# A hybrid decoder step on one core: values one slot behind their transposes, two banks and a ring of four for turned weights, one burst of projections a slot, and page values with the pages as the moving operand

## The chip, the cores and the metric

The program runs on one NeuronCore of a Trainium2 chip. Its metric is the device time of one execution in microseconds. The core has five engines that matter here: TensorE (PE, with PEld for its weight loads), VectorE (DVE), ScalarE (ACT), GpSimd (POOL) and SyncE (SP, which issues all DMAs). Each works through its own list of instructions in order and waits for the others at semaphores only.

## The reference

One step of a one-layer decoder: a prompt of 1024 new tokens behind 16 meta tokens, and 8 running sequences with one new token each and 2048 past positions in a paged cache.

```
n = rms_norm(x, g_mix)
q, k, v, xr, gr, gates = split(n @ w_in)              # 16 heads, 4 kv heads, 64 wide
# stick-breaking attention, per head:
z   = q @ k.T / 8 + bias                              # masked to keys before the query
w   = exp(log_sigmoid(z) + reverse_cumsum of log_sigmoid(-z) over later keys)
att = w @ v                                           # prompt: own keys; samples: 16 pages of 128 keys
xc   = causal_dwconv(xr)                              # 4 taps
hseq = rg_lru(xc)                                     # two 64x64-block gates, then a scan
x = x + (sigmoid(gate_a) * att + sigmoid(gate_b) * hseq * gelu(gr)) @ w_out
x = x + (gelu(ua) * ub) @ w_down                      # ua, ub: ConvFFN of rms_norm(x)
```

## The kernel before, in words

Five phases follow one another: `phase_qkv`, `phase_mix`, `phase_out`, `phase_ffn`, `phase_last`. The change touches `phase_mix` alone. Projections are made in three products of high and low parts (`project_part`, L87), 350 columns at a time.

`phase_mix` makes eight turns `i` (KT), one for each 128 channels, that is two heads (`a`), and turn `i` also does the paged attention of running sequence `i`, all 16 heads. A turn has 17 slots. A slot `s` takes one block of 64 queries, in the order of `BLOCK_ORDER` (11, 5, 12, 4, ..., 10, 6), which alternates long and short rows of keys (16 to 1040 of them). A block passes through a pipeline:

- TensorE `scores(i, s)`: q times k into the bank array `p_z` (L1151), mask added (L1158). `scores(i, s + 1)` is issued in slot `s`.
- ScalarE slot `s`: `score_out` copies the scores twice (L891, L892), `weights(s - 2)` takes the exponential of a finished argument (L897), then Exp and Ln of the softplus (L928, L929). VectorE slot `s`: `positive`, `summing` (the scan, L995) and `argument` (L1001) of block `s - 1`.
- TensorE slot `s`, with `v = s - LAG = s - 3`: `turn(v, n)` transposes the weights of up to four key blocks into the one bank `p_wt` (L1171); VectorE `turn_out` copies them to `w_t` (L974, ring of two); `values(v, n)` multiplies them with the values into `p_av` (L1186). VectorE `values_out` takes `p_av` away (L981). A block has one to three such groups `n`; all are numbered through by `group_of`, 27 a turn.

Beside this a slot of TensorE does a 17th of the turn's projections: `PLACES[s]` holds three short bursts of pieces (mostly two), for the bank pair `p_proj`. ScalarE copies each finished chunk out (L942), and the chunk after the next may begin. Chunks `rg` and `ig` (L1238) are single small products, and stand in slots 12 to 16. The order of TensorE's slot is: turn 0, burst, `decode`, values 0, turn 1, burst, values 1, turn 2, scores of the next slot, burst, values 2.

`decode(i, s)` is the paged part. Slots 0 to 7 transpose the key page pair `s` into `p_kt` (L1209), ScalarE copies it to `b_k_t` (L914, in its own slot `s`, before the chain below), and slots 1 to 8 multiply it with q (L1198). VectorE and ScalarE form the weights in slots 8 to 11. `V_STEPS` then multiplies the value pages, two steps in each of slots 12 to 15 (L1224): the page is the stationary operand and the weights of 8 heads are the moving one. Pages lie in a ring of two buffers. SP's `load_pages(i, j)` waits until step `j - 2` is through (`page_used`); `PAGES_AT` says in which slot of SP's loop it stands: keys `j = s + 2` in slots 0 to 7, values 10 to 15 in slots 12 to 14.

The gates of the last turn (class `Branch`) are worked off in the next: in slot 0 ScalarE runs a chain of table loads, Gelu, Tanh, Sqrt and Ln over 1050 columns (L605, L628), `act_gates` to `act_roots`, and VectorE follows in `late(0)` at the end of its slot 0.

SP at a turn's start: q for slots 0 and 1, page pairs 0 and 1, then (once the last scores of the old turn are through) the keys `k_in` (L798), further q. In its slot 2, behind page pair 4, it waits for the last `values` of the old turn and issues the four loads of `v_in` and `v_odd` (L820 to L826). `scores(0)` waits for `k_in`, `values(0)` for all four value loads.

## Time and profile before

| what | us |
|---|---|
| runs of the kernel before, median of 3 | 2318.98 |
| lowest and highest | 2315.67, 2320.23 |
| the profiled execution, its own time | 2312.59 |
| its span, first to last instruction | 2310.9 |
| TensorE busy in the span | 2027.3 (88%) |
| VectorE, ScalarE, GpSimd busy | 1216.0, 936.3, 330.4 |
| mean granted TensorE clock | 0.934 |
| mix phase | 216 to 1297 |

All durations below come from the one profiled execution. Its `scores(0)` of turns 0 to 7 start at 226.2, 342.2, 480.1, 614.8, 750.8, 884.5, 1020.2 and 1153.9 us. The clock share is 1 for 2.4 GHz and 0.5 for 1.2 GHz. In a timeline a row merges neighbouring instructions of one line; its length runs from the first start to the last end, ends overlap the next row's start, and the bracket gives the engine's idle time ahead of it and what ended that.

### The profile page before, as it was taken

The page shows a single profiled execution, that of the slowest core. Times are in us where ns is not written, and L with a number is a line of the kernel's source. Part 1 is how long each engine was busy: PE and PEld are TensorE (multiplying, and loading weights), DVE is VectorE, ACT ScalarE, POOL GpSimd, SP SyncE. Part 2 cuts the span into 40 slices and gives each one's busy share as a digit, 9 for nine tenths or more (in the row PEclk, how much of TensorE's full clock was granted, in tenths as well). Part 3 has the DMA queues.
Part 4 walks back from the last instruction along what each step waited for, and adds up shares of the span by engine and source line. Part 5 has one row for each costly group of instructions (what it writes and reads, how often), then busy time and mean ns, then how long its engine had stood idle before and what let it go on. Part 6 is the DMA issues. An engine that isn't in the chain of part 4 may idle for free. (4 is left out here: it accounts for less than half of the span.)

```text
span 2310.9 us, 42010 instructions
## 1 busy us (share of the span) xinstructions
PE 2027.3 (88%) x14708; PEld 1825.2 (79%) x14708; DVE 1216.0 (53%) x2023; ACT 936.3 (41%) x1498; POOL 330.4 (14%) x150
## 2 busy tenths in 40 slices
PE   4996998979898897989989598899999999999986
PEld 3896876767677686767778476799999999999985
DVE  6100645647465664747566634455545555455555
ACT  4111656565655756566475612222211222112213
POOL 4121100000010000001000300322212222122210
PEclk9998988989889898989989799899999999999998
DMA  3233322131322213132221221111111111111104
GB/s 118 87 89 90 83 66 63 48 82 47 85 64 57 72 48 83 47 84 65 63 66 51 77 95 73 45 55 46 40 33 54 45 45 36 36 54 45 45 19 162
DMA packets 206433, 148.23 MB, mean 64 GB/s; under 512 B 66485, under 2 KB 194550, under 8 KB 206228
## 3 DMA queue, kind: packets, MB, share of 16 engines
q1 hardware_dynamic: 206254, 145.99, 21.8%
q8 instruction: 94, 1.54, 0.3%
q14 instruction: 85, 0.70, 0.1%
HBM read 128.57 MB, written 17.61 MB: 63 GB/s over the span
## 5 line engine op out<-in xcount | busy, mean ns | idle before, releaser
L87 PE MATMUL d_p_up<-n_hi,d_w_hi 128*128 128x350 f32 x1056 | 343.7, 325 | 14.0 <-POOL d_w_lo L1563 7.7
L87 PE MATMUL d_p_up<-n_lo,d_w_hi 128*128 128x350 f32 x1056 | 342.8, 325 | 0.0
L87 PE MATMUL d_p_up<-n_hi,d_w_lo 128*128 128x350 f32 x1056 | 342.6, 324 | 0.0
L1710 DVE TENSOR_TENSOR mix<-mix,d_p_down 128x350 f32<-128x350 f32 x264 | 137.3, 520 | 320.7 <-PE d_p_down L1757 320.7
L87 PE MATMUL b_p_proj<-n_hi,b_w_hi 128*128 128x350 f32 x768 | 304.8, 397 | 0.0
L1607 ACT ACTIVATE d_up<-d_p_up 128x350 f32<-128x350 f32 x132 | 60.8, 462 | 499.5 <-PE d_p_up L87 499.5
L87 PE MATMUL b_p_proj<-n_lo,b_w_hi 128*128 128x350 f32 x768 | 260.9, 340 | 0.0
L87 PE MATMUL b_p_proj<-n_hi,b_w_lo 128*128 128x350 f32 x768 | 260.4, 339 | 0.0
L974 DVE COPY b_w_t<-b_p_wt 128x512 f32<-128x512 f32 (+5 forms) x216 | 119.2, 552 | 246.0 <-PE b_p_wt L1171 245.1
L852 POOL TENSOR_TENSOR b_w_lo<-w_raw,b_w_hi 128x1024 fp32r<-128x1024 f32 x33 | 82.5, 2501 | 960.1 <-ACT b_w_hi L868 960.1
L87 PEld LDWEIGHTS d_p_up<-n_hi,d_w_hi 128*128 128x128 f32 x1056 | 200.6, 190 | 15.0 <-POOL d_w_lo L1563 8.1
L87 PEld LDWEIGHTS d_p_up<-n_hi,d_w_lo 128*128 128x128 f32 x1056 | 200.6, 190 | 0.0
L87 PEld LDWEIGHTS d_p_up<-n_lo,d_w_hi 128*128 128x128 f32 x1056 | 200.4, 190 | 0.0
L1563 POOL TENSOR_TENSOR d_w_lo<-w_raw,d_w_hi 128x1024 fp32r<-128x1024 f32 x45 | 114.3, 2550 | 516.5 <-ACT d_w_hi L1593 516.5
L87 PEld LDWEIGHTS b_p_proj<-n_hi,b_w_hi 128*128 128x128 f32 x768 | 155.6, 203 | 39.6 <-issue 29.5
L1757 PE MATMUL d_p_down<-d_a_hi,d_wd_hi 128*128 128x350 f32 x480 | 157.9, 329 | 23.7 <-DVE d_a_lo L1701 23.7
L995 DVE TENSOR_TENSOR_SCAN b_sums<-b_sums 128x720 f32<-128x720 f32 (+16 forms) x136 | 169.7, 1247 | 13.7 <-ACT b_sums L929 13.6
L891 ACT ACTIVATE b_sums<-b_p_z,b_bias 128x720 f32<-128x720 f32 (+16 forms) x136 | 94.6, 696 | 160.3 <-PE b_p_z L1158 160.2
L1186 PE MATMUL b_p_av<-b_w_t,b_v_in 128*64 128x64 f32 (+1 forms) x1440 | 83.6, 251 | 84.6 <-DVE b_w_t L974 84.2
L87 PEld LDWEIGHTS b_p_proj<-n_lo,b_w_hi 128*128 128x128 f32 x768 | 156.5, 204 | 1.7
L1757 PE MATMUL d_p_down<-d_a_hi,d_wd_lo 128*128 128x350 f32 x480 | 157.1, 327 | 0.0
L1757 PE MATMUL d_p_down<-d_a_lo,d_wd_hi 128*128 128x350 f32 x480 | 156.5, 326 | 0.0
(241 smaller groups left out, 4138.1 us busy)
## 6 DMA issues: line engine op xcount, KB each, us to landing
w_raw<-in_w_in SPq DMA_DIRECT2D x45, 512.0 KB, 4.5
w_raw<-in_w_up SPq DMA_DIRECT2D x45, 512.0 KB, 3.7
b_page<-in_cache_k SPq DMA_DIRECT2D x128, 128.0 KB, 2.1
b_page<-in_cache_v SPq DMA_DIRECT2D x128, 128.0 KB, 2.1
w_raw<-in_w_down SPq DMA_DIRECT2D x22, 512.0 KB, 3.2
b_q_in<-q_scr SPq DMA_DIRECT2D x272, 32.0 KB, 2.2
q_scr<-a_q_stage SPq DMA_DIRECT2D x16, 260.0 KB, 3.4
b_k_in<-k_scr SPq DMA_DIRECT2D x16, 260.0 KB, 4.0
```

What stands on the lines that cost most here:

```text
L87: last = pe.matmul(out, w[:, k, :], x[:, k, col:col + CW], start=(k == 0 and w is w_hi and x is x_hi), stop=(k == KT - 1 and w is w_lo))
L852: pool.tensor_tensor(w_lo[:, slot, :, :], w_raw[:, slot, :, :], w_hi[:, slot, :, :].bitcast(F32), ALU.subtract).then_inc(w_lo_ready, 1)
L891: own.mark(act.activation(so, pz, ACT.Abs, bias=bias[:, 0:1]))
L974: dve.tensor_copy(w_t[0:rows, at, 0:here, :], p_wt[0:rows, 0:here, :]).then_inc(wt_out, 1)
L995: dve.tensor_tensor_scan(pos[:, ::-1], so[:, ::-1], pos[:, ::-1], 0.0, ALU.add, ALU.add)\
L1186: last = pe.matmul(p_av[HD * a:HD * (a + 1), 0:QB], v[0:size, m, :], w_t[0:size, at, r, QB * a:QB * (a + 1)], start=(n == 0 and r == 0), s ...
L1563: pool.tensor_tensor(w_lo[:, slot, :, :], w_raw[:, raw, :, :], w_hi[:, slot, :, :].bitcast(F32), ALU.subtract).then_inc(lo_ready, 1)
L1607: act.activation(up[:, u % 2, CW * c:CW * (c + 1)], p_up[:, n % 2, 0:CW], ACT.Copy).then_inc(up_out, 1)
L1710: dve.tensor_tensor(to, to, p_down[:, n % 4, 0:CW], ALU.add).then_inc(down_out, 1)
L1757: last = pe.matmul(p_down[:, n % 4, 0:CW], w[:, k, P * tile:P * (tile + 1)], a[:, k, CW * c:CW * (c + 1)], start=(k == 0 and w is wd_hi an ...
```

## The change

- TensorE does `values(v - 1)`, all groups, at the start of slot `s`, then `turn(v, 0)` and `turn(v, 1)`, all projection pieces of the slot in one burst, `turn(v, 2)`, `decode`, and the scores of the next slot. `p_wt` has two banks, `w_t` a ring of four groups (`W_T_AT`).
- Page values: the weights of 16 heads, with 16 columns of zeros beside them, are stationary, the page's 256 columns move. Page half `m` writes the partitions from `32 * (m % 4)`; the four partial sums are copied by VectorE (`decode_sum_out`) and added and sorted to heads by small products with `pick` in slot 1 of the next turn (`pick_heads`), and `decode_values_out` copies the result in VectorE's slot 2.
- `V_STEPS` and value pages 10 to 15 stand one slot later, and so do the samples' softplus (slot 10), their sum (11) and exponential (12). ScalarE copies key page pair `s - 1` in slot `s`, behind `score_out(s)`. SP issues the value loads in its slot 3 (`LAG`).
- The scores take two banks and 16 columns of `p_kt`; `p_av`, `p_pick` and the samples' scores `p_zd` share a bank, and so `decode` in slots 1 to 8 waits for `av_out`.

```diff
+W_T_AT = (0, 1, 2, 3, 0, 1, 2, 3, 0, 1, 2, 3, 0, 1, 2, 3, 0, 1, 2, 3, 0, 1, 2, 3, 0, 1, 2)
...
+def w_t_before(q):
+    return q - next(k for k in range(1, GROUPS) if W_T_AT[(q - k) % GROUPS] == W_T_AT[q % GROUPS])
+def p_wt_at(q):
+    return q % GROUPS % 2
+def p_wt_before(q):
+    return q - (2 if q % GROUPS else 1)
...
-V_STEPS = {12: (0, 1), 13: (2, 3), 14: (4, 5), 15: (6, 7)}
-PAGES_AT = {**{s: (s + 2,) for s in range(8)}, 12: (10, 11), 13: (12, 13), 14: (14, 15)}
+V_STEPS = {13: (0, 1), 14: (2, 3), 15: (4, 5), 16: (6, 7)}
+PAGES_AT = {**{s: (s + 2,) for s in range(8)}, 13: (10, 11), 14: (12, 13), 15: (14, 15)}
...
@@ SP
-                    for s in range(SLOTS - 2):
+                    for s in range(SLOTS - 1):
...
-                        if s == 2:
+                        if s == LAG:
                             sp.wait_ge(av_group, nth(i, GROUPS, GROUPS - 1))
...
@@ ScalarE, slots
                         score_out(i, s, first)
+                        if 1 <= s <= 8:
+                            act.wait_ge(page_used, nth(i, 16, s - 1, 2))
+                            act.activation(k_t[:, :, :].rearrange("p a c -> p (a c)"), p_kt[:, :],
+                                           ACT.Copy).then_inc(kt_out, 1)
                         if not first or s >= 2:
                             weights(i, s - 2)
...
-                        if s < 8:
-                            act.wait_ge(page_used, nth(i, 16, s, 2))
-                            if s:
-                                act.wait_ge(zd_done, nth(i, 8, s - 1))
-                            act.activation(k_t[:, :, :].rearrange("p a c -> p (a c)"), p_kt[:, :],
-                                           ACT.Copy).then_inc(kt_out, 1)
...
@@ VectorE, slots
                             values_out(i, v - 1)
+                        if s == 0 and not first:
+                            decode_sum_out(i)
+                        if s == 2 and not first:
+                            decode_values_out(i)
+                        if s == 9:
+                            decode_scores_out(i)
                         if u >= 0 or not first:
                             positive(i, u)
-                        if groups:
-                            turn_out(i, v, 0)
-                        if u >= 0 or not first:
                             summing(i, u)
-                        if groups > 1:
-                            turn_out(i, v, 1)
+                        for n in range(min(groups, 2)):
+                            turn_out(i, v, n)
                         if u >= 0 or not first:
                             argument(i, u)
...
@@ TensorE
+                def pick_heads(i):
+                    pe.wait_ge(vd_copied, nth(i, 1, 0))
+                    for kv in range(KVH):
+                        for odd in range(2):
+                            last = pe.matmul(p_pick[HD * odd:HD * (odd + 1), 2 * kv:2 * kv + 2],
+                                             vacc[:, HD * kv:HD * (kv + 1)],
+                                             pick[:, 4 * kv + odd:4 * kv + odd + 3:2], start=True, stop=True)
+                    last.then_inc(vd_picked, 1)
...
+                def decode(i, s, first):
+                    if 1 <= s <= 8 and (not first or s > LAG):
+                        pe.wait_ge(av_out, nth(i, SLOTS, s - LAG - 1, 1))
+                    if s == 1 and not first:
+                        pick_heads(i)
...
                         pe.wait_ge(page_arr[j % 2], 32 * nth(i, 8, 4 + j // 2))
-                        for pair in range(2):
-                            for n in range(2):
-                                last = pe.matmul(p_vd[pair], page[:, j % 2, n, P * pair:P * (pair + 1)],
-                                                 zd[:, 8 * pair:8 * (pair + 1), 2 * j + n],
-                                                 start=(j == 0 and n == 0), stop=(j == 7 and n == 1))
+                        for n in range(2):
+                            m = 2 * j + n
+                            last = pe.matmul(p_vd[32 * (m % 4):32 * (m % 4 + 1), :], zd_wide[:, :, m],
+                                             page[:, j % 2, n, :], start=(m < 4), stop=(m >= PAGES - 4))
...
@@ TensorE, slots
-                        if groups:
-                            turn(i, v, 0)
-                        for n in range(3):
-                            for piece in PLACES[s][n]:
-                                project_piece(i, *piece)
-                            if n == 0:
-                                decode(i, s)
-                            if n < groups:
-                                values(i, v, n)
-                            if n + 1 < groups:
-                                turn(i, v, n + 1)
-                            if n == 1 and s + 1 < SLOTS:
-                                scores(i, s + 1)
+                        for n in range(len(key_groups(unit(v - 1)[0])) if v >= 1 or not first else 0):
+                            values(i, v - 1, n)
+                        for n in range(min(groups, 2)):
+                            turn(i, v, n)
+                        for piece in PLACES[s]:
+                            project_piece(i, *piece)
+                        for n in range(2, groups):
+                            turn(i, v, n)
+                        decode(i, s, first)
+                        if s + 1 < SLOTS:
+                            scores(i, s + 1)
```

## Rows read from the trace of the kernel before

**Rows 1.** Windows, one turn of the mix phase; columns: busy time by engine, clock, DMA.

```profile
480.00:614.80 134.80, 117.23 (x1038) 97.40 (x1038) 80.20 (x137) 81.35 (x133) 9.79 (x4) 0.92 0.25 66
```

**Rows 2.** Waits, five turns (480 to 1154 us); columns: total, times, longest.

```profile
PE b_p_av L1186 <- DVE b_w_t L974: 59.6, 25, 7.1
...
PE b_p_z L1151 <- DMA b_k_in<-k_scr: 16.1, 4, 4.4
...
PE b_p_av L1186 <- DMA b_v_odd<-v_scr: 5.3, 5, 1.2
```

**Rows 3.** Timeline of TensorE, a turn's start; start, length, line, count, idle before.

```profile
609.61 0.75 PE L1238 MATMUL b_p_proj<-r_xc,b_gate_w 128*128 128x350 f32 x2
614.80 1.48 PE L1151 MATMUL b_p_z<-b_k_in,b_q_in 64*64 64x360 f32 x8 [4.44 <-DMA b_k_in<-k_scr]
...
624.53 0.63 PE L1209 MATMUL b_p_kt<-ident,b_page 128*128 128x128 f32 x4
632.22 1.12 PE L1186 MATMUL b_p_av<-b_w_t,b_v_in 128*64 128x64 f32 x16 [7.06 <-DVE b_w_t L974]
```

**Rows 4.** Timeline of TensorE, slots 2 to 5 of that turn.

```profile
643.10 0.64 PE L1209 MATMUL b_p_kt<-ident,b_page 128*128 128x128 f32 x4
...
650.70 0.69 PE L1186 MATMUL b_p_av<-b_w_t,b_v_odd 128*64 128x64 f32 x16 [0.79 <-DMA b_v_odd<-v_scr]
...
653.04 0.94 PE L1151 MATMUL b_p_z<-b_k_in,b_q_in 64*64 64x424 f32 x8
...
666.36 1.12 PE L1186 MATMUL b_p_av<-b_w_t,b_v_in 128*64 128x64 f32 x16 [2.76 <-DVE b_w_t L974]
```

**Rows 5.** Timeline of SP, the last slots of a turn and the next start.

```profile
593.29 3.10 SPq L777 DMA_DIRECT2D b_page<-in_cache_v  x4
...
607.53 1.14 SPq L798 DMA_DIRECT2D b_k_in<-k_scr  x2
```

**Rows 6.** Timeline of TensorE, page value steps 4 and 5 in slot 14.

```profile
591.81 0.51 PE L1224 MATMUL b_p_kt<-b_zd,b_page 128*128 128x8 f32 x4
...
592.62 0.59 PE L1224 MATMUL b_p_kt<-b_zd,b_page 128*128 128x8 f32 x4
```

**Rows 7.** Timeline of SP, page 4 and the value loads.

```profile
643.91 0.88 SPq L777 DMA_DIRECT2D b_page<-in_cache_k  x2
```

**Rows 8.** Timeline of ScalarE, slots 0 and 1.

```profile
617.95 0.75 ACT L897 ACTIVATE b_z<-b_z 128x656 f32<-128x656 f32 x1
619.11 0.60 ACT L914 ACTIVATE b_k_t<-b_p_kt 128x512 f32<-128x512 f32 x1 [0.41 <-PE b_p_kt L1209]
619.72 1.28 ACT L605 ACT_TABLE_LOAD   x1
...
635.53 0.53 ACT L897 ACTIVATE b_z<-b_z 128x400 f32<-128x400 f32 x1
```

**Rows 9.** Timeline of TensorE, from projection to values.

```profile
606.49 0.33 PE L87 MATMUL b_p_proj<-n_lo,b_w_hi 128*128 128x350 f32 x1
606.66 0.32 PE L87 MATMUL b_p_proj<-n_hi,b_w_lo 128*128 128x350 f32 x1
606.91 0.69 PE L1186 MATMUL b_p_av<-b_w_t,b_v_odd 128*64 128x64 f32 x16
```

**Rows 10.** Timeline of ScalarE, slot 15.

```profile
597.38 0.81 ACT L891 ACTIVATE b_sums<-b_p_z,b_bias 128x656 f32<-128x656 f32 x1 [4.11 <-PE b_p_z L1158]
...
600.80 0.45 ACT L942 ACTIVATE r_gb<-b_p_proj 128x350 f32<-128x350 f32 x1
```

**Rows 11.** Timeline of TensorE, the only fp32 product of 256 moving columns.

```profile
565.51 0.59 PE L1215 MATMUL b_p_kt<-b_spd,tri 128*128 128x256 f32 x2
565.94 0.59 PE L1216 MATMUL b_p_kt<-b_laterd,ones 128*128 128x256 f32 x2
```

**Rows 12.** Windows behind holes of 19 and of 7 us; the clock is the share PEclk.

```profile
226.20:232.20 6.00, 5.99 (x26) 4.70 (x26) 0.54 (x1) 3.11 (x5) 0.00 (x0) 0.50 0.67 188
...
632.20:641.80 9.60, 9.54 (x56) 7.58 (x57) 3.90 (x7) 9.54 (x15) 2.54 (x1) 0.50 0.04 7
```

More of the change, by code:

```diff
@@ L549, in spread @@
         assert all(n < GATE_FIRST for n, _, _ in here) or s >= 12
-        a = (len(here) + 2) // 3
-        b = a + (len(here) - a + 1) // 2
-        places.append([])
-        for part in (here[:a], here[a:b], here[b:]):
-            place = []
-            for n, k0, k1 in part:
-                if place and place[-1][0] == n and place[-1][2] == k0:
-                    place[-1] = (n, place[-1][1], k1)
-                else:
-                    place.append((n, k0, k1))
-            places[-1].append(place)
+        place = []
+        for n, k0, k1 in here:
+            if place and place[-1][0] == n and place[-1][2] == k0:
+                place[-1] = (n, place[-1][1], k1)
+            else:
+                place.append((n, k0, k1))
+        places.append(place)
     assert at == len(pieces)
@@ L756, in phase_mix @@
         masks = sem("b_masks")
-        passed = [sem(f"b_passed{s}") for s in range(3)]
+        passed = sem("b_passed")
         w_view = g.w_in.rearrange("o (k p) c -> p (o k) c", p=P)
@@ L845, in _ @@
                                    pattern=[[-1, P]], channel_multiplier=1).then_inc(inits, 1)
-                for n, (part, value) in enumerate(((gate_w[:, :, :], 0.0), (xc[:, LAST:COLS], 0.0), (zd[:, :, :], 0.0), (spd[:, :, PAGES:PAGES + 1], 0.0))):
+                for n, (part, value) in enumerate(((gate_w[:, :, :], 0.0), (xc[:, LAST:COLS], 0.0), (zd_wide[:, :, :], 0.0), (spd[:, :, PAGES:PAGES + 1], 0.0))):
                     pool.wait_ge(inits, n + 2)
@@ L960, in _ @@
                 own = Chain(dve, dve_step)
-                for s, n in ((summed, 2), (arg_ready, 1), (wt_out, 1), (av_out, 1), (att_out, 1)):
+                for s, n in ((summed, 2), (arg_ready, 1), (wt_out, 2), (av_out, 1), (att_out, 1), (vd_copied, 1)):
                     dve.sem_inc(s, n)
@@ L964, in _ @@
                 dve.wait_ge(masks, 3)
+                for n in range(4):
+                    dve.tensor_copy(pick[32 * n:32 * (n + 1), :],
+                                    g.ident[32 * n:32 * (n + 1), 32 * n:32 * n + HEADS]).then_inc(masks, 1)
                 def turn_out(i, s, n):
                     b, q0, nq, nk = unit(s)
[L969 to L971 removed]
+                    q = group_of(s, n)
+                    here, rows = len(key_groups(b)[n]), min(nk, P)
                     dve.wait_ge(wt_turned, nth(i, GROUPS, q, GROUPS))
[L973 to L974 removed]
+                    dve.wait_ge(av_group, nth(i, GROUPS, w_t_before(q), GROUPS))
+                    dve.tensor_copy(w_t[0:rows, W_T_AT[q % GROUPS], 0:here, :],
+                                    p_wt[0:rows, p_wt_at(q), 0:here, :]).then_inc(wt_out, 1)
                 def values_out(i, s):
@@ L1115, in _ @@
                     if s == 0:
+                        decode_sum_out(KT)
                         positive(KT, -1)
@@ L1150, in scores @@
                         for a in range(2):
-                            last = pe.matmul(p_z[QB * a:QB * (a + 1), 512 * bank:512 * bank + k1 - k0],
+                            last = pe.matmul(banks[bank][QB * a:QB * (a + 1), 0:k1 - k0],
                                              q_in[rows, Q_AT[s], a, :], k_in[rows, k0:k1],
@@ L1157, in scores @@
                         for a in range(2 if m < k1 else 0):
-                            last = pe.matmul(p_z[QB * a:QB * (a + 1), 512 * bank + m - k0:512 * bank + k1 - k0],
+                            last = pe.matmul(banks[bank][QB * a:QB * (a + 1), m - k0:k1 - k0],
                                              ident_b[rows, rows], never[rows, m - diagonal:k1 - diagonal],
@@ L1271, in _ @@
                     slots(i, False)
-                for v in range(-LAG, 0):
-                    for n in range(len(key_groups(unit(v)[0]))):
-                        turn(KT, v, n)
-                        values(KT, v, n)
+                for s in range(LAG + 1):
+                    for n in range(len(key_groups(unit(s - LAG - 1)[0]))):
+                        values(KT, s - LAG - 1, n)
+                    for n in range(len(key_groups(unit(s - LAG)[0])) if s < LAG else 0):
+                        turn(KT, s - LAG, n)
+                pe.wait_ge(av_out, nth(KT, SLOTS, -1, 1))
+                pick_heads(KT)
 def phase_out(nc, g, branch, sem):
```

119 lines of the change are left out of this document (63 added, 56 removed).

## The prediction, made before the changed kernel ran

> **What bounds the kernel now.** I read the windows first: a turn of the mix phase (one of eight, 134.8 us long here) has TensorE busy for 117.2 us, VectorE for 80.2 and ScalarE for 81.4 [rows 1]. So TensorE sets the pace, with 17.6 us of idle time and some half-clock time on top. The waits of the five turns from 480 to 1154 us say where that idle time is [rows 2]: 59.6 us for VectorE's copy of turned weights (`b_w_t`), 16.1 for the load of the keys, 5.3 for the second load of the values. The timeline places them. Each turn has a 4 us hole ahead of `scores(0)` [rows 3], a 7.06 us hole in slot 1 ahead of `values` [rows 3], one of 0.8 to 1.2 us ahead of the turn's first `values` and one of 2.3 to 2.8 us two slots later [rows 4]. What is left of the 59.6 us after five holes of 7.06 and five of 2.36 is 12.5, or 2.5 us a turn in small pieces.
>
> Behind two of the holes stands SP's own program order, and that decides this change. **Keys:** SP issues pages 14 and 15 of a turn, the two value pages, in one stretch from 593.29, each when the value step two before it has left its buffer; then it turns its loop, issues four q parts, four key pages, and only then the key load at 607.53 [rows 5]; `scores(0)` starts at 614.80 [rows 3]. TensorE's value step 4, which frees the buffer of page 14, ends at 592.62 [rows 6]. From that end to `scores(0)` SP's chain takes 22.2 us; over seven turns the part from page 14's issue to `scores(0)` is 19.7 to 21.5, mean 20.7, so 21.0 us from the step's end. **Values:** SP issues the page at 643.91 [rows 7] when the transposes that began at 643.10 are done (about 643.7), and behind it the four value loads; `values(0)` starts at 650.70, 7.0 us later [rows 4]. Other turns give 7.1.
>
> **Part 1, the page values move from slots 12 to 15 to slots 13 to 16.** In before, TensorE has 17 us of work between the end of step 4 in slot 14 and its last gate projection at 609.61 [rows 3, 6], and only 4 us of SP's chain stick out. After, step 4 lies in slot 15, and `decode` now stands at the end of a slot, behind all its projections. Left between step 4 and `scores(0)` are: step 5 (0.4), scores of slot 16 (0.7), values of five blocks (0.8), five transposes (0.6), five projection pieces (2.5), a gate projection (0.5) and steps 6 and 7 (1.0), together 6.5 us. SP's instructions between are the same. The hole becomes 21.0 - 6.5 = 14.5 us where it was 4.0: **+10.5 us, seven times, +74.**
>
> **Part 2, the value load moves from slot 2 to slot 3 of SP's loop.** It must, since the last `values` of the old turn moves a slot. But in SP's order it stands behind page 5, which waits for the transposes of `decode(3)`, and these are now nearly the last thing in slot 3. Behind them TensorE has one set of scores, 0.94 us [rows 4], and then `values(0)`, which needs the load. 7.1 - 1.0 = 6.1 us of hole where there was 1.1: **+5.0 us, eight times, +40.**
>
> **Part 3, the hole in slot 1.** In before, `values(-2)` waits for a VectorE copy that is queued behind `late(0)`, which waits for ScalarE's chain of tables and roots. With values one slot behind, this wait goes. What is late next is the page copy `b_k_t`. It used to stand ahead of ScalarE's chain (619.11) and now stands in slot 1, behind the chain, slot 0's Exp and Ln, the late Exp and the two score copies. `decode(1)` waits for it, and behind it TensorE has scores(2). ScalarE: its chain starts at 618.6 in place of 619.72, since page copy and wait are gone; 619.72 to 635.53 is 15.8 us [rows 8]; so the copy starts at 634.4 and ends at 635.0, 20.2 us after `scores(0)`. TensorE in before comes to its wait at 625.16, 10.4 us after `scores(0)` [rows 3]. After, it has four more pieces (2.0), the second transposes (0.4) and the five-block values of the old turn (1.0) ahead of it, and not `decode(1)` (1.5): 12.2 us. Hole 8.1 for 7.06: **+1.1 us, seven times, +8.** The wait of `decode` for `av_out` ends earlier (VectorE is through `late(0)` about 630), and `pick_heads` (0.5 us) lies inside this hole.
>
> **Part 4, values a slot behind, two banks, ring of four.** The copies are now done a slot before they are needed. The 2.36 us hole goes (VectorE has 12 us of work in slots 3 and 4, and that now fits): -17 over seven turns. So do the small waits: 2.5 a turn, -18. If VectorE stays late in places, both could be half of that.
>
> **Part 5, one burst of projections a slot.** TensorE pays at each change between 128-wide work and the 64-wide scores and values: a projection pass starts 0.16 us after the last, but `values` starts 0.25 after it [rows 9]. I count 81 such changes in a turn; after, three a slot, 51, and some four round the page values. 26 fewer by 0.1 us by eight: -21. From below this is 0, if the changes are paid elsewhere. Against it stands a new wait: slots 13 and 15 have three or four short chunks, and with two banks the third needs ScalarE's copy of the first. In slot 15, ScalarE reads scores at 597.38 and has chunk 13 copied only at 601.25, 3.9 us later [rows 10]; TensorE, with all pieces together, wants that bank 2.0 us after its scores, 1.8 us after 597.38 at the most. It waits 2.1 us, and about 0.5 in slot 13: +2.6, eight times, +21. Queued behind it are value step 4 and so SP's chain.
>
> **Part 6, page values with pages moving.** A step is eight passes, from 591.81 to 592.62: 0.81 us, about 0.11 a pass with the changes between [rows 6]. After it is four passes of 256 moving columns, which take 0.215 each in the only row of that shape (two from 565.51 to 565.94) [rows 11]. If they run one after another, 0.86 a step and nothing is gained. But two neighbouring column tiles run side by side in `values` (sixteen in 0.69) [rows 9], and the two products of a step write different column tiles: 0.43. No row shows 32 columns; four at once would give 0.22. I take 0.43: 0.45 saved in each of the five steps that lie ahead of SP's chain, in all eight in the last turn: -19, with -28 and 0 as ends. The Trainium skill ("TensorE: Matmul & The Clock Gate", "Back-to-back issue gap") gives a matmul N / 2.4 + 2.5 ns, so that moving 256 columns costs 109 ns where 8 cost some 25, the page's floor. It speaks against the swap; by its price the eight steps go from 1.6 to 3.5 us a turn, an estimate, and the sum would be 34 higher. The rows show 0.11 for 8 columns, since the 128-wide load of weights stands behind each, so I go by them.
>
> **Clock.** After a hole the granted clock is 1.2 GHz for a while: 0.50 for 9.6 us after the 7.06 us hole at 632.2, 0.50 for 6.0 us after the 19 us hole ahead of 226.2 [rows 12]; over the turns, 3.1 to 9.6, mean 6.8, after a 7 us hole and 3.3 after a 4 us hole. The keys' hole goes from the second kind to the first kind or turn 0's (+1.3 us), the values' hole from mean 2.5 to 6.5 slow us (+2), the one in slots 5 and 6 goes (-1.7): +1.6 a turn, +12.
>
> VectorE's eight small copies become one of 256 columns and two of 8, and one memory set before the first turn grows; VectorE and GpSimd are not the bound, 0. The end of the phase gains two steps in a row, +1.
>
> **Sum.** 74 + 40 + 8 - 17 - 18 - 21 + 21 - 19 + 12 + 1 = +81 us. The profiled execution took 2312.6 us (span 2310.9); with the sum 2394. The runs' median, 2319.0, lies 6 us above it, their lowest 3. I put the time at 2395. A measurement of this kernel tells 0.2%, about 5 us, from no change.
>
> **Rivals.**
> A, the forecast: both SP chains bare, chance 0.70, own range 2355 to 2425.
> B, one of the two holes does not grow, because its work ahead turns out longer than I count (VectorE or ScalarE late in slot 16 or 3, in time that passes anyway): 81 - 40 to 81 - 74 and their share of the clock, some 2325 to 2355. Against it: each queue order is fixed in the code. 0.11; a tenth of this is within 0.2%.
> C, faster: the next turn's keys and values arrive in time, since SP runs further ahead than in before, and the ordering gains stand alone. Without 74 and 40 and 11 of the clock the sum is -44: 2275. It decides from the point where both holes together grow by less than 6 us a turn. For it: page buffers that are freed early in a slot would let SP run on. Against it: step 4 and the transposes of slot 3 are last in their slots. 0.07.
> D, slower still: fewer changes gain nothing (+21), half the waits on VectorE stay (+17) and page values stay as dear (+19): 2455. 0.07.
> E, only the page values fail to gain: the passes of 256 columns run in a row, 4 by 0.215 = 0.86 a step, what eight passes of 8 columns take now [rows 6, 11]: 81 + 19, 2415. 0.05. This is as far as rows go with the skill's rule of part 6.
>
> Chances: A, D, E and nine tenths of B are slower, C is faster: slower 0.92, same 0.01, faster 0.07. The range that holds 8 in 10 takes A with the ends of parts 4 to 6 (about 30 up, 45 down), and some of B and D: 2345 to 2430.
>
> **What will show it.** Each turn of after should have: a hole of 13 to 15 us ahead of `scores(0)`, ended by the key load, with the key load issued 14 to 15 us after value page 14; a hole of about 6 us ahead of the turn's first `values`, ended by the load of `v_odd`, whose issue follows `decode(3)`; a hole of about 8 us in slot 1, now at the page scores, ended by ScalarE's copy of `b_k_t`; no waits on `b_w_t` above 0.5 us; some 2 us on `b_p_proj` in slot 15; page value steps of 0.4 to 0.5 us; turns of about 146 us. The prediction is wrong if SP is not the last to arrive at a turn's start, or if the pair of page products does not overlap.

## The result

The changed kernel takes 2371.4 us (median of 4 runs, 2364.8 to 2373.2), the kernel before on the same chip 2317.3 (4 runs). The ratio is 1.023, 95% interval 1.0203 to 1.0256: slower by 54 us, where 76 were forecast. The profiled execution's span went from 2310.9 to 2363.1 us.

First the page of the changed kernel: busy time and share of the span by engine, then the granted clock in 40 slices.

```profile
PE 1972.6 (83%) x14580; PEld 1789.8 (76%) x14580; DVE 1173.9 (50%) x1987; ACT 940.9 (40%) x1514; POOL 327.2 (14%) x150
...
PEclk9998988979889797988979789799999999999998
```

TensorE does less and is a smaller share of a longer span. The windows show it for one turn; this row answers to [rows 1].

```profile
494.94:634.03 139.09, 108.37 (x1021) 91.80 (x1022) 74.39 (x130) 81.99 (x135) 9.59 (x4) 0.88 0.24 63
```

What TensorE waits for in five turns (494 to 1204 us), total, times, longest; it answers to [rows 2]:

```profile
PE b_p_z L1182 <- DMA b_k_in<-k_scr: 83.1, 6, 14.2
PE b_p_misc L1220 <- DMA b_v_odd<-v_scr: 26.1, 5, 5.3
PE b_p_misc L1248 <- ACT b_k_t L933: 21.0, 5, 4.4
PE b_p_misc L1230 <- DVE mix L1009: 16.3, 5, 3.7
PE b_p_proj L1287 <- ACT r_gb L967: 10.5, 5, 2.1
PE b_p_proj L1287 <- issue: 9.1, 5, 1.8
PE b_p_misc L1220 <- DVE b_w_t L1001: 2.8, 5, 0.6
```

The 59.6 us for `b_w_t` have become 2.8. The 16.1 for the keys have become 83.1, the 5.3 for the values 26.1, and there are four new lines. TensorE's timeline places them (lines as in the changed kernel: L1182 scores, L1230 `pick_heads`, L1248 page scores, L1220 `values`, L1287 gate projections, L1274 page values); it answers to [rows 3, 4, 6].

```profile
494.94 1.48 PE L1182 MATMUL b_p_z<-b_k_in,b_q_in 64*64 64x360 f32 x8 [14.00 <-DMA b_k_in<-k_scr]
...
510.32 0.63 PE L1230 MATMUL b_p_misc<-b_pick,b_posd 128*64 128x2 f32 x16 [2.27 <-DVE mix L1009]
...
515.39 1.87 PE L1248 MATMUL b_p_misc<-q_block,b_k_t 128*128 x8 [4.43 <-ACT b_k_t L933]
...
538.68 1.55 PE L1220 MATMUL b_p_misc<-b_w_t,b_v_odd 128*64 128x64 f32 x24 [5.28 <-DMA b_v_odd<-v_scr]
...
590.90 0.83 PE L1287 MATMUL b_p_proj<-r_xc,b_gate_w 128*128 128x350 f32 x2 [1.82 <-issue]
...
610.83 0.86 PE L1287 MATMUL b_p_proj<-r_xc,b_gate_w 128*128 128x350 f32 x2 [2.10 <-ACT r_gb L967]
...
613.04 0.67 PE L1274 MATMUL b_p_kt<-b_page,b_zd 128*32 128x256 f32 x8
613.64 0.57 PE L1182 MATMUL b_p_z<-b_k_in,b_q_in 64*64 64x200 f32 x8
```

And SP's own, at the turn's start and at the value loads; it answers to [rows 5, 7].

```profile
475.11 3.10 SPq L800 DMA_DIRECT2D b_page<-in_cache_v  x4
481.73 3.06 SPq L809 DMA_DIRECT2D b_q_in<-q_scr  x4
486.34 3.21 SPq L800 DMA_DIRECT2D b_page<-in_cache_k  x4
489.86 1.14 SPq L821 DMA_DIRECT2D b_k_in<-k_scr  x2
...
532.68 0.86 SPq L800 DMA_DIRECT2D b_page<-in_cache_k  x2
533.81 0.34 SPq L843 DMA_DIRECT2D b_v_in<-v_scr  x1
```

Page 14 is issued at 475.11, the keys 14.75 us later, and `scores(0)` starts at 494.94, 19.8 us after the page. Over seven turns this is 19.2 to 20.0 us, where it was 19.7 to 21.5 before: SP's chain is about as long, and TensorE has only 6 us of work beside it.

**A ledger.** The time of a stretch is TensorE's idle time, plus its work at full clock, plus half of the busy time spent at half clock. I summed these from the trace over the mix phase, from turn 0's `scores(0)` to the first matmul of `phase_out` (L1435, now L1485): 1075.6 us before (226.21 to 1301.77), 1126.6 after (225.53 to 1352.17).

| part, us | before | after | change | forecast |
|---|---|---|---|---|
| idle | 133.0 | 239.5 | +106.6 | +109 |
| of it keys' hole, 7 times | 26.8 | 96.7 | +69.9 | +74 |
| values' hole, 8 times | 8.0 | 41.5 | +33.5 | +40 |
| slot 1, 7 times | 49.0 | 51.3 | +2.3 | +8 |
| other waits for `b_w_t` | 36.9 | 4.4 | -32.5 | -35 |
| ahead of projections and page values | 0 | 33.4 | +33.4 | +21 |
| end of the phase | 12.1 | 12.2 | +0.1 | +1 |
| work at full clock | 862.5 | 802.0 | -60.5 | -40 |
| half clock (half of 160.3, 170.2) | 80.2 | 85.1 | +5.0 | +12 |

The idle time came out as forecast. What was 30 us too high is the rest: the work fell by 20 us more, and the clock cost 7 less.

### The profile page after: what moved, and what is told of

Its sections match the earlier page's. It is cut to its first block and busy times, and to the rows that moved or that the text cites. A ratio compares the mean times of both kernels' runs of the same rounds, so it can differ in the third digit from the quotient of the medians.

```text
span 2363.1 us, 41678 instructions
## 1 busy us (share of the span) xinstructions
PE 1972.6 (83%) x14580; PEld 1789.8 (76%) x14580; DVE 1173.9 (50%) x1987; ACT 940.9 (40%) x1514; POOL 327.2 (14%) x150
## 3 DMA queue, kind: packets, MB, share of 16 engines
q1 hardware_dynamic: 206254, 145.99, 21.3%
## 5 line engine op out<-in xcount | busy, mean ns | idle before, releaser
L87 PE MATMUL b_p_proj<-n_hi,b_w_hi 128*128 128x350 f32 x768 | 279.9, 364 | 0.0
L1009 DVE COPY mix<-b_p_misc 128x64 f32 (+2 forms) x136 | 29.8, 219 | 420.3 <-PE b_p_misc L1220 417.9
L1182 PE MATMUL b_p_z<-b_k_in,b_q_in 64*64 64x360 f32 (+16 forms) x1024 | 103.0, 465 | 115.9 <-DMA b_k_in<-k_scr 115.9
```

The lines of the kernel that those rows point to most:

```text
L87: last = pe.matmul(out, w[:, k, :], x[:, k, col:col + CW], start=(k == 0 and w is w_hi and x is x_hi), stop=(k == KT - 1 and w is w_lo))
L1009: dve.tensor_copy(g.mix[:, bass.ds(i if s >= 0 else i - 1, 1), FIRST + q0:FIRST + q0 + nq] .rearrange("p a c -> p (a c)"), p_av[:, 0:nq]). ...
L1182: last = pe.matmul(banks[bank][QB * a:QB * (a + 1), 0:k1 - k0], q_in[rows, Q_AT[s], a, :], k_in[rows, k0:k1], start=True, stop=k1 <= diagonal)
```

## The experiments

The same ledger for each kernel, a mean over six turns (the start of turn 1 to the start of turn 7), in us a turn. Half-clock time is the busy part of it. The ratio to the kernel before, run on the same chip as each, has its 95% interval.

| kernel | turn | idle | half clock | work | keys' hole | ratio |
|---|---|---|---|---|---|---|
| before | 135.3 | 17.0 | 20.9 | 107.8 | 3.8 | 1 |
| after | 142.0 | 31.1 | 21.3 | 100.2 | 13.8 | 1.023 (1.0203-1.0256) |
| 1 keys first | 136.6 | 25.3 | 22.1 | 100.2 | 7.0 | 1.0006 (0.998-1.0032) |
| 2 values first | 137.7 | 28.1 | 17.3 | 100.9 | 13.8 | 1.0052 (1.0027-1.0076) |
| 3 both | 130.5 | 21.3 | 16.4 | 101.0 | 6.7 | 0.9843 (0.9797-0.9888) |
| 4 before, steps late | 139.8 | 22.7 | 18.2 | 108.0 | 9.3 | 1.011 (1.0066-1.0155) |
| 5 one column tile | 145.7 | 29.8 | 22.8 | 104.5 | 12.1 | 1.0308 (1.0267-1.0348) |
| 6 values behind turns | 143.4 | 29.5 | 22.2 | 102.8 | 13.8 | 1.0268 (1.0235-1.03) |
| 7 two pieces ahead | 138.9 | 28.0 | 21.7 | 100.1 | 11.5 | 1.0085 (1.0057-1.0112) |
| 8 is 3 and 7 | 124.4 | 17.2 | 12.9 | 100.8 | 3.9 | 0.9707 (0.9673-0.9742) |
| 9 convolution early | 139.9 | 31.0 | 17.1 | 100.4 | 13.8 | 1.0161 (1.0128-1.0194) |
| 10 is 8 and 9 | 124.2 | 16.8 | 13.4 | 100.7 | 3.6 | 0.964 (0.9607-0.9673) |
| 11 page 0 on VectorE | 121.5 | 13.7 | 14.4 | 100.7 | 3.7 | 0.9585 (0.9544-0.9626) |
| 12 before, both loads first | 132.3 | 16.4 | 15.4 | 108.2 | 2.7 | 0.991 (0.9879-0.9941) |

### 1 to 3: is it SP's order?

In the changed kernel, the key load goes ahead of q parts 0 and 1 and page pairs 0 and 1 (1), the value loads go ahead of page pair 5 (2), or both (3).

```diff
+                    sp.wait_ge(qk_done, nth(i, SLOTS, SLOTS - 1))
+                    for half in range(2):
+                        sp.dma_start(k_in[HD * half:HD * (half + 1), :], g.k_scr[bass.ds(group, 1), :, :]
+                                     .rearrange("a p c -> p (a c)")).then_inc(k_arr, 16)
                     load_q(i, 0)
                     load_q(i, 1)
                     load_pages(i, 0)
                     load_pages(i, 1)
-                    sp.wait_ge(qk_done, nth(i, SLOTS, SLOTS - 1))
-                    for half in range(2):
...
-                        for j in PAGES_AT.get(s, ()):
-                            load_pages(i, j)
                         if s == LAG:
...
+                        for j in PAGES_AT.get(s, ()):
+                            load_pages(i, j)
```

> The changed kernel with one edit: SP issues the key load at the top of its loop, ahead of q for slots 0 and 1 and of page pairs 0 and 1. Theory (SP's program order makes the 14 us hole ahead of scores(0)): the key load is issued 6 to 7 us after value page 14 in place of 14.6, the hole falls by about 8.2 us to 5.7, seven times 58 us with some 6 of the clock: about 2308 us. Rival (the load's own landing or crowded queues make the hole): issue earlier, but hole and time within 10 us of 2371.

> The changed kernel with one edit: in SP's slot 3 the four value loads stand ahead of page pair 5. Theory (they wait behind the transposes of decode(3)): they are issued at the start of TensorE's slot 3, the 5.2 us hole ahead of the first values is 0 to 0.5, eight times 5 us with some 8 of the clock: about 2322 us. Rival (the hole is the last old values in slot 3 plus the landing time, so that the order with the page does not matter): hole still 3 to 5 us, 2355 to 2371.

> The changed kernel with both edits of SP's order. Theory (the two are independent and nothing else waits just behind them): the two gains add, about 2260 us, below the kernel before by 2%. Rival (another wait is close behind, on ScalarE's or VectorE's lists): the sum falls short by 20 us or more.

They took 2320.5, 2329.0 and 2284.2 us. Against the changed kernel that is 52, 41 and 90 us by the ratios: each hole is SP's order, and both edits together give 90 where the two alone give 93. But the times lie 12, 7 and 24 us above the expectations: of both holes a part stayed, and the third falls short by as much as its rival said, which expected another wait close behind. Some 6 to 8 us of the gain with the keys first are not in the table: the hole ahead of the phase's first `scores(0)`, in turn 0, went from 19.1 to 11.1 us as well. With the keys first, SP's and TensorE's timelines read:

```profile
603.11 3.86 SPq L800 DMA_DIRECT2D b_page<-in_cache_v  x4
610.33 2.10 SPq L817 DMA_DIRECT2D b_k_in<-k_scr  x2
612.80 3.51 SPq L809 DMA_DIRECT2D b_q_in<-q_scr  x4
```

```profile
617.52 1.48 PE L1182 MATMUL b_p_z<-b_k_in,b_q_in 64*64 64x360 f32 x8 [7.44 <-DMA b_q_in<-q_scr]
```

Here the key load is out 7.2 us after the page, in the other turns 6.2 to 6.7, and not 14.5 to 15.1. The hole fell by 6.8 us, to 7.0 where 5.7 was expected, because the load of q, now behind the keys, ends it: the wait that ends last changed its name. With the values first, the hole ahead of `values(0)` is 1.2 to 1.6 us (5.1 to 5.3 without), and the half-clock time behind it is gone too, 4.0 us a turn.

### 4: the late page values in the kernel before

```diff
-V_STEPS = {12: (0, 1), 13: (2, 3), 14: (4, 5), 15: (6, 7)}
-PAGES_AT = {**{s: (s + 2,) for s in range(8)}, 12: (10, 11), 13: (12, 13), 14: (14, 15)}
+V_STEPS = {13: (0, 1), 14: (2, 3), 15: (4, 5), 16: (6, 7)}
+PAGES_AT = {**{s: (s + 2,) for s in range(8)}, 13: (10, 11), 14: (12, 13), 15: (14, 15)}
...
-                    for s in range(SLOTS - 2):
+                    for s in range(SLOTS - 1):
```

> The kernel before with one edit: page value steps in slots 13 to 16 and value pages 10 to 15 a slot later, nothing else. Theory (the place of value step 4 sets the key load): step 4 comes 8 us later, the hole ahead of scores(0) grows from 4 to about 11.5 us, seven times 7.5: about 2372 us. Rival (the long hole of the changed kernel comes from its other edits, the projections in one burst or decode at the end of a slot): within 10 us of 2317.

2346.0 us, +1.1%, or 26 us where about 53 were expected. The same edit opens the same hole with nothing else changed, by the same chain:

```profile
607.36 3.10 SPq L777 DMA_DIRECT2D b_page<-in_cache_v  x4
...
618.10 4.97 SPq L777 DMA_DIRECT2D b_page<-in_cache_k  x4
623.38 1.14 SPq L798 DMA_DIRECT2D b_k_in<-k_scr  x2
```

```profile
628.42 1.48 PE L1151 MATMUL b_p_z<-b_k_in,b_q_in 64*64 64x360 f32 x8 [10.33 <-DMA b_k_in<-k_scr]
```

From page 14's issue to `scores(0)` it is 21.1 us here (19.4 to 21.1 over the turns; 19.7 to 21.5 before). The hole is 9.3 us in the mean and not 11.5, and the busy part at half clock fell by 2.7 us a turn besides. In the old order of a slot more of TensorE's work stands behind step 4 than I had counted. Of the 10.0 us that the keys' hole grew in the changed kernel, 5.5 belong to the later slots alone. The other 4.5 are left for the rest of the change, above all `decode` at the end of its slot; no run separates them.

### 5: do the page products run side by side?

All products write the same 32 partitions, in the changed kernel. The sums in the other 96 partitions are then not page values, so this kernel leaves out most of the paged attention's result; its instructions and their sizes stay.

```diff
-                            last = pe.matmul(p_vd[32 * (m % 4):32 * (m % 4 + 1), :], zd_wide[:, :, m],
-                                             page[:, j % 2, n, :], start=(m < 4), stop=(m >= PAGES - 4))
+                            last = pe.matmul(p_vd[0:32, :], zd_wide[:, :, m],
+                                             page[:, j % 2, n, :], start=(m == 0), stop=(m == PAGES - 1))
```

> The changed kernel, with both products of a page value step, and of all steps, writing the same 32 partitions (the sums of the other 96 partitions are then not page values, so the decode part of the output is not the reference's; every instruction and its size stays). Reading so far: two steps take 0.60 us because their four products write four different column tiles and run side by side. If so, here they run in a row: 16 passes of 256 moving columns at 0.215 us (the two earlier rows of that shape) is 3.4 us a turn where the changed kernel has 1.2, and step pairs take about 1.7 us. 1.7 us of that lies between step 4 and the end of the slots, where SP's chain covers it, so +1.0 to +2.2 us a turn, about 2371 + 12 = 2383 (2379 to 2389). Rival: the short time is that of a pass with 32 stationary columns as such, whatever it writes: step pairs stay at 0.6 us and the time at 2371.

2390.2 us. Two steps, eight passes, now read:

```profile
615.28 1.94 PE L1274 MATMUL b_p_kt<-b_page,b_zd 128*32 128x256 f32 x8
```

Single passes start 0.216 us apart, the price of [rows 11] (0.215) within a nanosecond, where in the changed kernel eight take 0.60 (613.04 to 613.64). Work rose by 4.3 us a turn, the keys' hole fell by 1.7 as steps 6 and 7 filled it. The loss is 18 us by the ratio; the time lies 1 us above the range given.

### 6: what is a change of width worth?

```diff
-                        for n in range(len(key_groups(unit(v - 1)[0])) if v >= 1 or not first else 0):
-                            values(i, v - 1, n)
                         for n in range(min(groups, 2)):
                             turn(i, v, n)
+                        for n in range(len(key_groups(unit(v - 1)[0])) if v >= 1 or not first else 0):
+                            values(i, v - 1, n)
```

> The changed kernel, with the old slot's values issued behind the transposes of the slot and not ahead of them, so that scores and values (both 64 wide) no longer stand side by side: some 17 slots a turn with two more changes of width. Theory of the prediction's part 5: a change costs about 0.1 us, so +3.4 us a turn, eight turns, +27 less what SP's waits cover: 2392 (2385 to 2400), with the turn's TensorE work 111 going to 114 us. Rival: the changes of width are free where the order removes them and the busy time fell for another reason: 2371 within 5.

2377.3 us. In slots at full clock and without a hole the price is plain. `scores(5)` and `scores(10)`, first in the changed kernel, then here:

```profile
825.48 0.41 PE L1182 MATMUL b_p_z<-b_k_in,b_q_in 64*64 64x104 f32 x8
...
854.83 1.09 PE L1182 MATMUL b_p_z<-b_k_in,b_q_in 64*64 64x512 f32 x8
```

```profile
834.75 0.41 PE L1182 MATMUL b_p_z<-b_k_in,b_q_in 64*64 64x104 f32 x8
...
865.05 1.09 PE L1182 MATMUL b_p_z<-b_k_in,b_q_in 64*64 64x512 f32 x8
```

29.35 us against 30.30: 0.19 us a slot. A slot has two more changes between 128-wide and 64-wide work, 0.095 us each. It also loses the step from scores (64x64) straight to values (128x64); where that is counted as a change too, there is one more a slot, at 0.19. The run can't tell these two counts apart. Over a turn the work rose by 2.6 us, which is 21 in eight turns. But the time rose by only 6 (medians) to 9 us (ratio), where 14 to 29 were expected, and the intervals of the two kernels overlap; the cover that the expectation named was priced too low. The idle time fell by 1.6 us a turn. I put this to work added ahead of the waits in slots 1, 4 and 12, which fills them. What a change is worth in the end depends on what stands behind it.

### 7 and 8: fewer pieces ahead of the page values

In slots 13 and 15 only the first two pieces of projection stand ahead of the third transposes, `decode` and the next scores; in the changed kernel (7) and in the third experiment's (8).

```diff
-                        for piece in PLACES[s]:
+                        ahead = {13: 2, 15: 2}.get(s, len(PLACES[s]))
+                        for piece in PLACES[s][:ahead]:
                             project_piece(i, *piece)
...
+                        for piece in PLACES[s][ahead:]:
+                            project_piece(i, *piece)
```

> The changed kernel, with only the first two projection pieces of slots 13 and 15 ahead of the third transposes, the page value steps and the next scores, and the rest behind them. Theory: the waits for a projection bank (1.8 in slot 13, 2.1 in slot 15, 0.5 more) fall to 1.5 or less together, and value step 4 comes earlier by the bank wait and by the pieces put behind it, so that the keys' hole falls by about 2 to 3 us from 13.4 to 14.2. Together 5 us a turn: 2335 (2325 to 2345). Rival 1: the bank waits come back at the next bank, since ScalarE's copies are what is late in these slots: only the keys' hole shrinks, 2352. Rival 2: what is put behind step 4 only moves the same waits, and nothing is gained: 2371.

> The changed kernel with the key load and the value loads issued ahead of the page loads (the third experiment, 2284) and the two-piece order of slots 13 and 15. If the gains add up as they did for the two loads, 2284 - 36 = 2248 (2240 to 2262), keys' hole 4.5 to 5.5 where it was 7.3. Rival: with the key load issued early the keys' hole is bounded by the end of the old turn's scores and not by step 4, so only the bank waits go, 2284 - 20 = 2264.

2336.9 and 2246.9 us, within 2 us of both. The parts were less exact. The 2.1 us bank wait of slot 15 went, but the wait in slot 12 stayed at 1.82, and step 5 now comes before its page:

```profile
601.27 0.65 PE L1274 MATMUL b_p_kt<-b_page,b_zd 128*32 128x256 f32 x4 [0.20 <-DMA b_page<-in_cache_v]
603.25 0.66 PE L1274 MATMUL b_p_kt<-b_page,b_zd 128*32 128x256 f32 x4 [1.32 <-DMA b_page<-in_cache_v]
```

The keys' hole is 2.3 us smaller (in 8: 6.7 to 3.9). In 7 a turn got 3.1 us shorter, all of it idle time.

### 9 to 11: slot 12, and what is late next in slot 1

The 1.82 us ahead of the first gate projection carried no name ("issue"). VectorE's timeline of the changed kernel has one:

```profile
589.51 1.29 DVE L1054 SCALAR_TENSOR_TENSOR r_xc<-r_xr,r_pc,r_xc 128x1040 f32<-128x1040 f32 x1
```

It ends at 590.80, the projection that reads `r_xc` starts at 590.90. Experiments 9 (the changed kernel) and 10 (the eighth's) make this step in VectorE's slot 9:

```diff
-                    if s in (7, 8, 11):
-                        j = {7: 2, 8: 1, 11: 0}[s]
+                    if s in (7, 8, 9):
+                        j = {7: 2, 8: 1, 9: 0}[s]
```

> The changed kernel, with VectorE's last step of the convolution (line 1054) in its slot 9 and not 11. Theory: the wait of 1.82 us at the first gate projection of slot 12 is not for a projection bank; it ends when this step ends at 590.80 (the matmul starts at 590.90), because VectorE reaches it late and TensorE, with all projections in one burst, early. Then it goes here, but ScalarE's copy of chunk 10 (597.74 to 598.19) is next, and some 1.2 us come back in slot 13 as a real bank wait: -0.6 to -1.8 us a turn and some clock, 2361 (2352 to 2367). Rival: the wait is for the bank, as the prediction had it for the other slots: the 1.82 stays and the time is 2371.

> The version with both loads early and two pieces ahead in slots 13 and 15 (2247), with the same convolution step in slot 9. In slot 13 the bank wait can't come back, since two pieces go first, so the 1.82 goes whole, eight times, and with it some time at half clock in slot 12: 2247 - 15 - 8 = 2224 (2215 to 2238). Rival: it comes back as a later wait, for a page or for ScalarE's copies: 2243.

2352.4 and 2232.8 us. In 9 the wait of slot 12 is gone and comes back in slot 13, for ScalarE's copy, as expected:

```profile
591.72 0.86 PE L1287 MATMUL b_p_proj<-r_xc,b_gate_w 128*128 128x350 f32 x2 [1.48 <-ACT r_gb L967]
```

The idle time of a turn hardly moved (31.1 to 31.0), and yet the turn is 2.1 us shorter. It is the clock. In the changed kernel slot 12 has 2.37 us of idle time in two pieces, and in six of seven turns (1 to 7) the granted clock is 0.5 for 2.9 to 6.2 us behind it; in 9, with 0.55 us there and 1.46 in slot 13, it has none in any of them. Windows of the changed kernel behind that wait, of turn 4 and of turn 2, where the clock held:

```profile
870.65:877.10 6.45, 6.45 (x25) 5.35 (x27) 0.65 (x5) 3.49 (x6) 2.40 (x1) 0.53 0.00 0
```

```profile
590.90:597.40 6.50, 6.50 (x49) 5.65 (x50) 2.69 (x9) 5.86 (x11) 2.41 (x1) 1.00 0.00 0
```

The first did 25 matmuls in the time of the second's 49. The expectation gave the clock no number; it was nearly the whole gain of 9, which at 2352.4 is at the low end of its range.

Experiment 10 is 14 us below 8, where 23 were expected, and the intervals just touch (0.9673). Its 1.82 us did not go whole. In slot 13 a transpose now waits for VectorE's copy, 1.2 us in each of the eight turns:

```profile
554.01 0.33 PE L1203 MATMUL b_p_wt<-ident,b_z 128*128 128x128 f32 x1 [1.20 <-DVE b_w_t L1001]
```

The expectation had argued that no projection bank could make TensorE wait there, and named a page or ScalarE in its rival; it was VectorE. In the ledger the turns of 8 and 10 differ by 0.2 us only, in part because 8's profiled execution was its fastest (2239.7 us).

Experiment 11 is 10 with the copy of key page pair 0 made by VectorE in its slot 1:

```diff
-                        if 1 <= s <= 8:
+                        if 2 <= s <= 8:
...
+                        if s == 1:
+                            dve.wait_ge(page_used, nth(i, 16, 0, 2))
+                            dve.tensor_copy(k_t[:, :, :].rearrange("p a c -> p (a c)"), p_kt[:, :])\
+                               .then_inc(kt_out, 1)
```

> The version before (both loads early, two pieces ahead, convolution early), with the copy of key page pair 0 done by VectorE in its slot 1, ahead of the late steps, and not by ScalarE behind its chain. Theory: in slot 1 TensorE waits 4.1 to 4.4 us for ScalarE's copy, and what is late next is scores(2), which waits for ScalarE to have read the scores of slot 1, 0.4 us before that copy starts; the decode work of 1.5 us fits ahead of it. So about 2 us a turn are gained, not 4.4: 2224 - 16 = 2208 (2200 to 2216). Rival: the whole 4.4 us goes, 2224 - 33 = 2191.

2219.9 us, 13 us less than 10 (16 expected), 4.2% under the kernel before. That is 4 us above its range, which started from the 2224 expected of 10, and the intervals of the two overlap; the turns in the ledger differ by 2.7 us. Slot 1 now reads:

```profile
591.43 0.63 PE L1234 MATMUL b_p_misc<-b_pick,b_posd 128*64 128x2 f32 x16 [2.44 <-DVE mix L1009]
...
596.03 1.58 PE L1186 MATMUL b_p_z<-b_k_in,b_q_in 64*64 64x392 f32 x8 [1.17 <-ACT b_z L919]
```

What was late next is `scores(2)` behind ScalarE's read of the scores, as the theory had it: 0.8 to 2.0 us stay where 4.1 to 4.4 were.

### 12: the same two loads in the kernel before

> The kernel before, with the key load ahead of q parts 0 and 1 and page pairs 0 and 1, and the four value loads ahead of page pair 4. It asks whether the changed kernel's order of work is worth anything once SP's order is mended in both. Theory: the keys' hole of 4.0 us goes, since SP's chain gets 7 us shorter (as it did in the changed kernel, 14.0 to 7.3), with 3.3 us at half clock behind it; of the values' hole of 1.1 nothing is left. 2319 less 7 x (4.0 + 1.6) less 8 x 1.1 = 2271 (2262 to 2285), which is under the 2284 of the changed kernel with the same two edits: then the change as such is a loss even with the loads mended, and only its further mends carry it. Rival: what is late next at a turn's start (ScalarE's scores out, the first key page) takes the place of the keys' load at once: 2300, and the changed kernel with the loads mended is ahead by 16.

The edit is that of experiments 1 and 2, with page pair 4 for 5. It took 2298.0 us: the theory said 2271, the rival 2300. Some 6 us of the gain stand ahead of turn 0; of the 3.0 us a turn, 2.7 are the clock (half clock 20.9 to 15.4) and only 0.6 idle time, and the work rose by 0.4. Its keys and q loads on SP's timeline, and `scores(0)` behind them:

```profile
594.18 1.20 SPq L794 DMA_DIRECT2D b_k_in<-k_scr  x2
595.75 2.98 SPq L786 DMA_DIRECT2D b_q_in<-q_scr  x4
```

```profile
603.66 1.31 PE L1151 MATMUL b_p_z<-b_k_in,b_q_in 64*64 64x360 f32 x8 [3.78 <-issue]
```

The keys' hole went from 3.8 to 2.7 us in the mean, not to 0. The keys had landed at 598.80 and this slot's q at 599.16 by the trace, and TensorE's last product ended at 599.88. The scores wait 3.8 us more for nothing that the profile names, at the place where TensorE turns its loop. In the turn at 869.34 it is the same: keys landed at 865.73, q at 866.10, TensorE done at 866.68, a hole of 2.66. VectorE turns its loop there too, and stands idle for 2.4 to 2.7 us in these six turns, with no name either:

```profile
602.42 0.23 DVE L981 COPY mix<-b_p_av 128x64 f32 x1 [2.52 <-issue]
```

Where turn 1 starts, which enters the loop and does not turn it, the hole is 0.43 and q lands 0.2 us before its end. In five of the other six turns the inputs had landed before TensorE was done; in the turn at 1002.33 q landed 1.5 us before the end of its hole of 2.85. So holes of 2.3 to 4.0 us stand at the turn of the loop, nearly all by themselves (that it is the loop is argued from the place; no run unrolled it). The kernel before shows it too: at 750.82 and 1153.92 the keys had landed 2.2 and 2.1 us before `scores(0)`, and the hole has no name.

```profile
750.82 1.33 PE L1151 MATMUL b_p_z<-b_k_in,b_q_in 64*64 64x360 f32 x8 [4.02 <-issue]
```

The 16.1 us of [rows 2], though put down to the key load, were only partly its to give. The rival named ScalarE or the first key page as late next; it was neither, only its size was right.

Both kernels with SP's order mended stand at 0.991 and 0.9843: the new order of work is then worth 0.7%, some 15 us, though the intervals overlap a little (0.9879 and 0.9888).

## Why the prediction was right, and where it was off

- **What bounds the kernel** was read rightly. Both holes stand behind SP's program order; experiments 1 to 4 close or open them by that alone.
- **Part 1, keys' hole:** 13.4 to 14.2 us where 14.5 was worked out (in the mean 10.0 us more than before, for 10.5), the key load 14.5 to 15.1 behind page 14 (14 to 15 forecast). In the turn that starts at 634.03, step 4 ends about 613.4: SP's chain took 20.6 us for 21.0, TensorE's work beside it 6.5 for 6.5. The prediction took the 4 us of before for what sticks out of SP's chain. That holds for five of the seven holes at most, since the turn of TensorE's loop stands at the same place (experiment 12).
- **Part 2, values' hole:** 5.1 to 5.3 for 6.1. From page 5's issue to `values(0)` it is 6.0 us (532.68 to 538.68), where 7.1 was taken; [rows 4, 7] have 6.8.
- **Part 3, slot 1:** it ends at `b_k_t`, 20.4 us after `scores(0)` (20.2 forecast), but in two pieces. `pick_heads` was put inside the hole; it waits itself, 2.3 to 3.7 us, for VectorE's `values_out`, which ends 15.3 us after `scores(0)`. Together 6.7 to 8.1 for 8.1.
- **Part 4, `b_w_t`:** 32.5 us for 35.
- **Part 5, width changes:** the term was too small. Counted over the trace, changes between 128-wide and 64-wide work fell from 592 to 292 in the phase, 37 fewer a turn; at experiment 6's 0.095 that is 28 us, where 21 were forecast. The prediction's count, three a slot, takes the step from scores to values for a change too. So counted 24 a turn went (81 to 57, for 26), but then a change costs 0.19 by the same experiment and not 0.1, and that is 36 us. What the ledger leaves for them, once the page values are taken out, is 34.
- **The bank waits** were 2.1 and 0.1 us in slots 15 and 13, for 2.1 and 0.5. What failed is the list itself: the first gate projection of slot 12 also moved forward in the burst and found VectorE's convolution unfinished, 1.82 us eight times, 14.6 us that no term held. It cost more by the clock behind it (experiment 9).
- **Part 6, page values:** a step took 0.89 us before (eight passes 0.11 us apart). It takes 0.30 where its page is there, for 0.43: the price chosen let two neighbouring tiles overlap, and four do. The second step of a slot often waits for its page, and over all 64 steps the mean is 0.40. The saving is 31 us (57.0 to 25.8 by the starts in the trace) for 19. A second error is in the arithmetic: TensorE's 6.5 us of work inside the keys' hole were already taken with the cheap steps, and still only five of the eight steps were counted as saved. All eight belong in the sum, another 10 us. `pick_heads`, which no term held, took 4.4 us of work back. Page values, `pick_heads` and the 34 us above make up the 60.5 us. The 109 ns that the prediction quotes for 256 columns is half of what [rows 11] and experiment 5 show for a pass.
- **Clock:** +5 us for +12. Half-clock time shifted rather than grew: less where the `b_w_t` waits were, more behind the holes ahead of slot 4's values and of slot 12's gate projection.
- **Rivals.** A came true, at 2371 inside its own range. C is near experiment 3, which has the values' hole gone and the keys' halved: 2284, where the rival said 2275. B did not happen, since both holes grew as worked out. The pair of page products did overlap, so neither D nor E.

Against the profiled execution the sum was 29 us high (+81 for +52.2): 20 by the work (12 for the page values, 10 of them for the three steps left out, and 13 for the width changes, less 4 for `pick_heads`), 16 by the sizes of the three large holes, 7 by the clock, less 15 for the wait that no term held. The profiled execution lay 7 us under its kernel's median, and so the forecast ended 24 high. That errors of both signs partly cancelled is luck, and makes the total look better than its parts.

## What to carry to other kernels

When an instruction is moved later, ask which DMA queue's next entry waits for it, and count the work that stands behind it on the bounding engine against that queue's whole chain: here one slot later cost 1.1% by itself (experiment 4), and moving the load in SP's order gave 2.2% back (experiment 1). Bursts that are made long move every piece in them earlier, so each piece's inputs have to be checked, not only its output bank. A wait of 2 us is not worth 2 us: here one brought as much again by the clock (experiment 9), and work added in front of a hole can be free.

## What the runs showed of the hardware

- Four column tiles of 32 run side by side in fp32 with 128 rows: eight passes of 256 columns in 0.60 us against 0.216 us each in a row (experiment 5), a factor of 2.9. The Trainium skill ("TensorEngine Tiling (Array Packing)", "Available Configurations") lists four tiles of 128 by 32. By that, and by its "Theoretical Speedup" of up to 4, the traces agree, with 2.9 reached.
- With 2.4 us of idle time in slot 12, in two pieces of 0.55 and 1.82 us, the granted clock fell to 1.2 GHz in six of seven turns, for up to 6.2 us behind them. With 0.55 us there and 1.5 us in slot 13 it fell in none (experiment 9).
- Values behind the transposes, and not right behind the scores, cost 0.19 us a slot, 0.095 for each change between 128-wide and 64-wide work (experiment 6).
- At the turn of TensorE's loop 2.3 to 4.0 us stay idle. In five of six turns the inputs had landed before the hole began (experiment 12).
